# K and V of a hybrid decoder step as split single-pass tiles, with the scan, page loads and selection rounds rearranged around them

### What does this kernel compute?

```python
h = x + 0.5 * _swiglu(_rms_norm(x, g_ffn1), w_ffn1_in, w_ffn1_out)
hn = _rms_norm(h, g_mix)                      # 512 prompt rows + 8 x 4 sample rows, 1024 wide
u, q, k, v, qi, ki, wi, gs, ga = _mixer_proj(hn, w_in)   # u, q, k, v: 512 columns each
s5_y, s_re, s_im = _s5_branch(u, s0_re, s0_im, p)        # scan over time, then outputs and final states
# attention over the keys that the indexer selects
score = sum_h(wi[h] * relu(qi[h] @ ki.T))     # causal; prompt: 4 blocks of 128 queries
_, idx = top_k(score, 128)                    # sample: 256 of 1028, its past keys in pages
att = softmax(q @ k[idx].T + bias) @ v[idx]   # 8 heads of 64; sample k, v from cache pages
mixed = sigmoid(gs) * s5_y + sigmoid(ga) * (att @ w_att_proj)
h = h + mixed @ w_out
h = h + 0.5 * _swiglu(_rms_norm(h, g_ffn2), w_ffn2_in, w_ffn2_out)
return _rms_norm(h, g_final), k, v, ki, s_re, s_im       # for prompt and sample; all f32
```

### What does the change do?

K and V become eight split tiles of 128 features in the order high x high, high x low, low x high; each result is turned to token rows one tile later (the last one behind the first S5 outputs). The weight splits of these tiles stand between the scan's steps on VectorE. `hn_low` is made earlier on GpSimd. SyncE asks for q's last tile ahead of the four sample loads, issues 12 index pages between the weight loads, and asks for the second page group of step 1. The scan is signalled before the final states. The first prompt block's 16 selection rounds move into the index sums, and four rounds of the last block move behind two index page copies.

```diff
@@ -440,7 +441,7 @@
             n_ += cnt
         EV0 = 1
-        UQ = 8
+        UQ, KV = 16, 8
         SPLIT = UQ + 16
         HN_SPLIT, U_SPLIT, G_SPLIT = 4, 4, 4
         att_w_in = ((w_ready[0], sl_[0] + 16), (ga_in[0], 64), (w_ready[1], sl_[1] + 16), (ga_in[1], 64))
@@ -611,19 +612,26 @@
         MM0 = 1
         ALLT = n_
-        ACT_PAGES, POOL_PAGES = 6, 20
-        SP_PAGES = NB * NPAGE - 4 * ACT_PAGES - POOL_PAGES
+        ACT_PAGES, POOL_PAGES, SP_EARLY = 2, 20, 12
+        SP_PAGES = NB * NPAGE - KV * ACT_PAGES - POOL_PAGES
         def kidx_page(eng, i, landed="kidx_in"):
             pg = eng.value_load(pt_sb[0:1, bass.ds(i, 1)], min_val=0, max_val=t["cache_kidx"].shape[1] - 1)
             eng.dma_start(one(kidx, i), t["cache_kidx"][0][bass.ds(pg, 1), :, :].rearrange("a p d -> p (a d)")).then_inc(s[landed], 16)
-        def page_load(eng, first, src, g, c, i, r):
+        def page_load(eng, first, src, g, c, i, r, landed=None):
+            landed = landed or kv_in[first // 2][r]
             eng.wait_ge(s["kv_used"], i * 4 + (16 * c + 8 * g + r + 1))
             for k in range(first, first + 2):
                 pg = eng.value_load(pt_sb[0:1, bass.ds(i * 4 + (32 * g + 8 * k + r), 1)], min_val=0, max_val=src.shape[0] - 1)
-                eng.dma_start(kpage[r][k], src[bass.ds(pg, 1), :, :].rearrange("a p d -> p (a d)")).then_inc(kv_in[first // 2][r], 16)
+                eng.dma_start(kpage[r][k], src[bass.ds(pg, 1), :, :].rearrange("a p d -> p (a d)")).then_inc(landed, 16)
+        def page_landed(half, r, count):
+            if (half, r) != (1, 1):
+                return kv_in[half][r], 32 * count
+            return (kv_in[half][r], 32 * (count - 1)) if count > 1 else (s["second_step_in"], 32)
         def page_loads(eng, first):
@@ -635,7 +643,10 @@
                         for r in (1, 2):
                             eng.wait_ge(s["tbm_done"], 24 + 4 * r)
-                            page_load(eng, first, src, g, c, 0, r)
+                            if first == 0 or r == 2:
+                                page_load(eng, first, src, g, c, 0, r)
+                            if first == 0 and r == 1:
+                                page_load(eng, 2, src, g, c, 0, r, landed=s["second_step_in"])
                         eng.wait_ge(s["mm_done"], MM0 + ALLT)
                         page_load(eng, first, src, g, c, 0, 3)
                         for r in range(4):
@@ -702,10 +713,17 @@
             sp.wait_ge(s["zeroed"], 2)
             for k in range(CH):
                 sp.dma_start(uch[16 * k:16 * k + 16, :, 0:NC], scr_u[k].rearrange("q (g c) n -> c (q g) n", c=GC)).then_inc(s["u_in"], 16)
+            load_tile("q", 3, C_Q)
             for k in range(NS):
                 sp.dma_start(uch[64 + 16 * k:80 + 16 * k, :, NC:UC], scr_us[k].rearrange("q (g c) n -> c (q g) n", c=GC)).then_inc(s["u_in"], 16)
-            load_tile("q", 3, C_Q)
-            load("kv", (0, rows("w_in"), C_K, 256))
+            for i in range(KV):
+                load_tile("kv", i, C_K)
+                if i == 2:
+                    sp.wait_ge(s["chunk_inputs"], 4)
+                    sp.wait_ge(s["par_in"], 16 * PARAMS)
+                if i >= 2:
+                    for k in range(2):
+                        kidx_page(sp, 2 * (i - 2) + k)
             for g in range(2):
                 sp.dma_start(row_tok[:, g, :], t[f"row_tok{g}"]).then_inc(s["sample_const_in"], 16)
@@ -1110,17 +1126,21 @@
                 else:
                     pe.wait_ge(s["lag_kernels_out"], 2)
                     pe.wait_ge(s["rhs_high"], HN_SPLIT)
-                for p, (w, x) in enumerate(((slot_high[slot], h_high), (slot_low[slot], h_high), (slot_high[slot], u_low))):
-                    if p == 1:
+                low_first = tl < UQ - KV
+                terms = [(slot_high[slot], h_high), (slot_low[slot], h_high), (slot_high[slot], u_low if low_first else hn_low)]
+                for p, (w, x) in enumerate(terms if low_first else (terms[0], terms[2], terms[1])):
+                    if w is slot_low[slot]:
                         pe.wait_ge(s["low_by_dve"], tl + 1)
                     if p == 2 and tl == 0:
                         pe.wait_ge(s["rhs_low"], U_SPLIT)
+                    if p == 1 and tl == UQ - KV:
+                        pe.wait_ge(s["rhs_low"], U_SPLIT + HN_SPLIT)
                     for k in range(DK):
                         for h in range(2):
                             ins = pe.matmul(ps[:, 4 * slot + h, 0:HALF], w[:, P * k:P * k + P], x[:, k, h * HALF:(h + 1) * HALF],
                                             start=(p == 0 and k == 0), stop=(p == 2 and k == DK - 1), skip_group_check=True)
                 ins.then_inc(s["mm_done"], 1)
-            for tl in range(UQ):
+            for tl in range(UQ - KV):
                 linear_tile(tl)
                 if tl == 0:
                     turn_index_keys()
@@ -1142,37 +1162,24 @@
                 ins.then_inc(s["chunk_inputs"], 1)
             pe.wait_ge(s["chunk_inputs_out"], 4)
-            def turn_keys(j):
-                if j:
-                    pe.wait_ge(s["keys_out"], j)
-                for tt in range(5):
-                    m = P if tt < 4 else 32
-                    dst = ps[:, 3, P * tt:P * tt + P] if tt < 4 else ps[:, 7, 0:32]
-                    ins = pe.transpose(dst, ktok[0:m, tt, P * j:P * j + P], ident[0:m, 0:m])
-                ins.then_inc(s["keys_turned"], 1)
-            def kv_body(i, slot, n, ready):
-                pe.wait_ge(w_ready[slot], ready)
-                pe.wait_ge(s["evac"], n + (EV0 - 1))
-                if i == 2:
-                    pe.wait_ge(s["evac"], n + EV0)
-                w = wslot[:, slot, 0:2048].rearrange("p (k n) -> p k n", k=DK)
+            def turn_rows(i):
+                b = 4 * ((first_tile["kv"] + i) % 2) + 2
+                src = kT[:, i, :] if i < 4 else values_t[:, i % 2, :]
+                pe.wait_ge(s["evac"], EV0 + first_tile["kv"] + i + 1)
+                if i >= 2:
+                    pe.wait_ge(s["rows_out"], i - 1)
                 for tt in range(4):
-                    acc(ps[:, 4 * slot + tt // 2, 256 * (tt % 2):256 * (tt % 2) + 256],
-                        [(hn[:, k, tok_out(tt)], w[:, k, :]) for k in range(DK)])
-                    if i >= 2 and tt % 2:
-                        turn_keys(2 * i - 4 + tt // 2)
-                sample_cols(4 * slot + 2, lambda k, c: w[:, k, 64 * c:64 * c + 64]).then_inc(s["mm_done"], 1)
-            for i in range(4):
-                n = first_tile["kv"] + i
-                kv_body(i, n % 2, n, slot_base["kv"][n % 2] + 16 * (i // 2 + 1))
-            pe.wait_ge(s["evac"], EV0 + first_tile["gs"])
+                    pe.transpose(ps[:, b, P * tt:P * tt + P], src[:, P * tt:P * tt + P], ident[:])
+                pe.transpose(ps[0:32, b + 1, 0:P], src[:, SEQ:NT], ident[:]).then_inc(s["rows_turned"], 1)
+            for i in range(KV):
+                linear_tile(UQ - KV + i)
+                if i:
+                    turn_rows(i - 1)
             pe.wait_ge(s["toep_in"], 16 * 4 * CH)
-            pe.wait_ge(s["keys_out"], 4)
             pe.wait_ge(s["scan_done"], 1)
+            pe.wait_ge(s["evac"], EV0 + first_tile["kv"] + KV)
             def outputs(q4):
                 pair = ((2 * q4, slice(0, 64)), (2 * q4 + 1, slice(64, P)))
                 quad = [(4 * q4 + g2, P * g2) for g2 in range(4)]
@@ -1199,15 +1206,20 @@
                                        ybuf[:, j % 2, k, :, :].rearrange("p g i -> p (g i)"), ident[0:UC, 0:UC])
                 ins.then_inc(s["y_turn"], 1)
             for q4 in range(4):
+                if q4 == 1:
+                    pe.wait_ge(s["rows_out"], KV)
                 outputs(q4)
+                if q4 == 0:
+                    turn_rows(KV - 1)
                 if q4:
                     turn_outputs(q4 - 1)
             turn_outputs(3)
+            pe.wait_ge(s["scan_done"], 2)
             pe.wait_ge(s["y_turned"], 1)
             for c in range(2):
                 pe.transpose(ps[:, 0, P * c:P * c + P], fin_s[:, c, :, :].rearrange("p b g -> p (b g)"), ident[:])
                 ins = pe.transpose(ps[0:GP, 0, 256 + P * c:384 + P * c], fin_p[:, c, :], ident[:])
-            ins.then_inc(s["fin_mm"], 1)
+            ins.then_inc(s["y_turn"], 1)
             cols = [(0, 512), (512, 1024), (1024, NKEY)]
@@ -1369,7 +1381,7 @@
                 for j in parts:
                     if j == 0:
                         for half in range(2):
-                            pe.wait_ge(kv_in[half][i % 4], 32 * (n // 4 + 1))
+                            pe.wait_ge(*page_landed(half, i % 4, n // 4 + 1))
                         if n:
                             pe.wait_ge(s["k_out_act"], n)
                     if j == 2 and n:
@@ -1443,7 +1455,7 @@
                     pe.wait_ge(s["sample_probs_out"], g + 1)
                 b = VALUE_BANK[g]
                 for half in range(2):
```

(101 more changed lines are left out.)

### What does the profiler show before the change?

The page is one execution under the profiler, slowest core; times in us unless marked ns, Lnnn a source line. Parts: engine busy times, 40 slices in busy tenths (PEclk is TensorE's granted clock), DMA queues, the critical chain, the costliest instruction groups (busy, mean ns, idle before and its releaser), DMA issues.

```text
span 1386.4 us, 28612 instructions
## 1 busy us (share of the span) xinstructions
PE 1326.0 (96%) x11286; PEld 1253.6 (90%) x11286; DVE 828.8 (60%) x1392; ACT 550.5 (40%) x810; POOL 380.4 (27%) x501
## 2 busy tenths in 40 slices
PE   6999999999999998997999999999989999999996
PEld 5999999999997897884999888779989999999996
DVE  4355545565555346994998533236888648855864
ACT  4433222212234252124877634224644324522444
POOL 4124434367981501122557632200000000000000
PEclk8999999999999999998999999999999999999998
DMA  9758778877333473235222498973345436533431
GB/s 133 209 182 254 254 230 265 259 232 255 103 109 94 72 119 94 74 103 81 77 62 62 120 310 279 327 246 109 93 159 182 120 99 186 171 107 122 130 92 65
DMA packets 244673, 216.26 MB, mean 156 GB/s; under 512 B 32001, under 2 KB 203145, under 8 KB 244570
## 3 DMA queue, kind: packets, MB, share of 16 engines
q1 hardware_dynamic: 202272, 138.38, 34.1%
q0 software_dynamic: 21808, 66.12, 16.0%
q10 hardware_dynamic: 20490, 10.36, 3.5%
HBM read 182.22 MB, written 31.41 MB: 154 GB/s over the span
## 4 chain that ended last, share of the span: by engine, by line
PE 90%; DVE 3%; ACT 2%; DMA 1%; issue 1%; SPq 1%; ACTq 0%; POOL 0%; POOLq 0%; DVEq 0%
PE ps L836 32%; PE ps L930 16%; PE ps L980 10%; PE ps L814 6%; PE ps L1295 4%; PE ps L1418 4%; PE ps L1311 4%; PE ps L1120 3%; PE ps L1378 2%; PE ps L1492 1%; PE ps L1390 1%; PE ps L1072 1%; PE ps L1449 1%; PE ps L1326 1%; PE ps L1335 1%
## 5 line engine op out<-in xcount | busy, mean ns | idle before, releaser
L2226 DVE TENSOR_TENSOR w_low<-wraw,w_high 128x1024 fp32r<-128x1024 f32 (+1 forms) x121 | 150.2, 1243 | 142.2 <-ACT w_high L1556 126.4
L1556 ACT ACTIVATE w_high<-wraw 128x1024 fp32r<-128x1024 f32 x75 | 79.4, 1060 | 242.8 <-PE ps L836 239.4
L836 PE MATMUL ps<-hn_high,w_high 128*128 128x272 f32 x704 | 146.7, 290 | 2.9 <-DVE w_low L2226 2.9
L836 PE MATMUL ps<-hn_high,w_low 128*128 128x272 f32 x704 | 146.5, 290 | 0.0
L836 PE MATMUL ps<-hn_low,w_high 128*128 128x272 f32 x704 | 146.0, 289 | 0.0
L836 PEld LDWEIGHTS ps<-hn_high,w_high 128*128 128x128 f32 x704 | 111.7, 190 | 3.0 <-issue 3.0
L836 PEld LDWEIGHTS ps<-hn_low,w_high 128*128 128x128 f32 x704 | 111.6, 190 | 0.0
L836 PEld LDWEIGHTS ps<-hn_high,w_low 128*128 128x128 f32 x704 | 110.7, 190 | 0.0
L836 PE MATMUL ps<-act_high,w_high 128*128 128x272 f32 x464 | 96.6, 289 | 2.6 <-DVE act_low L2226 1.3
L836 PE MATMUL ps<-act_high,w_low 128*128 128x272 f32 x464 | 96.0, 288 | 0.0
L836 PE MATMUL ps<-act_low,w_high 128*128 128x272 f32 x464 | 95.8, 288 | 0.0
(11 more groups left out here) (451 smaller groups left out, 3140.2 us busy)
## 6 DMA issues: line engine op xcount, KB each, us to landing
wraw<-in_w_ffn_in SPq DMA_DIRECT2D x44, 512.0 KB, 5.5
wraw<-in_w_ffn_out SPq DMA_DIRECT2D x32, 512.0 KB, 4.4
sums_even<-in_w_ffn_in POOLq DMA_DIRECT2D x44, 256.0 KB, 4.3
scr_w<-sums_even POOLq DMA_DIRECT2D x44, 256.0 KB, 4.0
wfront<-scr_w SPq DMA_DIRECT2D x44, 256.0 KB, 3.4
wraw<-scr_w SPq DMA_DIRECT2D x44, 256.0 KB, 3.6
wfront<-in_w_ffn_in SPq DMA_DIRECT2D x33, 256.0 KB, 3.2
wraw<-in_w_ffn_in SPq DMA_DIRECT2D x33, 256.0 KB, 3.3
```

Of the source, the lines that this page charges most:

```text
L836: ins = pe.matmul(ps[:, bank + h, 0:HALF], a[:, k, :], x[:, lo_at(k) if x is x_lo else k, h * HALF:(h + 1) * HALF], start=(k == 0 and a is ...
L1556: act_e.activation(wh[:, j % 2, :, :], wraw[:, j, :, :], ACT.Copy).then_inc(s["hi_done"], 1)
L2226: return dve.tensor_tensor(o, a, b, op)
```

### How long did it take before?

| | |
|---|---|
| median of 3 runs | 1390.2 us (1388.04 to 1395.67) |
| profiled execution, its time and span | 1388.08 us, 1386.4 us |
| granted TensorE clock, mean | 0.978 |
| PE busy | 1326.0 us (96%) |
| DVE, ACT, POOL busy | 828.8, 550.5, 380.4 us |
| PE's share of the chain that ended last | 90% |
| K and V tiles on PE | 536.68 to 601.86 us |
| S5 scan on DVE | 536.80 to 578.47 us |
| one weight split on DVE (128x1024) | 1.24 us |
| one selection round on DVE, 256 wide | 0.98 us |

### Faster or slower?

The edit saved 1.4% of the run time.

The changed kernel takes 1373.55 us (median of 4 runs, 1372.15 to 1373.98), against 1392.93 us (1388.04 to 1398.79) for the kernel before beside it: ratio 0.9857, 95% interval 0.9814 to 0.9901, so 1.0 to 1.9% faster. The two profiled executions lie closer together, 1373.98 and 1388.08 us: 14.1 us. The kernel before scatters more (1385.6 to 1397.2 us in 18 further runs), and its profiled execution was among its faster ones. What the traces explain is the 14.1 us.

What follows compares the result with a forecast made beforehand. The prediction took TensorE to bound the kernel, with 90% of the chain that ended last. Gains of 11.7 - 0.6 + 2.8 + 4 = 17.9 us, less 1.9 for stalls, gave 16 us: 1374 us, 8 in 10 between 1368 and 1382.

Steps and rivals of the forecast that it cites:

- K,V block, forecast at 55.4 us: On TensorE, eight tiles, seven turns and one eviction would take 55.4 us in place of 67.1, 11.7 us less.
- 1.9 us aside for stalls of the weight supply: In the sum of gains, 1.9 us was deducted for small stalls of the tight weight supply.
- 6.8 us from a tile's request to its high half: Weight supply: issue 1.7, landing 4.06 and high half 1.06 make 6.8 us, against 7.5 until TensorE wants the tile.
- the feared way to no gain: Index pages between weight loads delay each tile's landing by 2 us; with a late K page the time is 1386 us.
- The scan doesn't hold the outputs: Before the S5 outputs, VectorE's scan would signal near 585 us, ahead of the last K,V tile ending near 588.
- The rounds go into idle time: 16 selection rounds fill VectorE's idle gaps of the logits stage; four fit behind index pages, where it waited 6.2 us.
- 2.8 us from q's last weight tile: Asking ahead of the sample loads takes 5.3 us out of SyncE's path, saving the 2.8 us TensorE waited there.
- 4 us from the K page: SyncE asking for the second page group removes most of the 4.9 us wait for a K page, counted as 4.
- not by 0.6: At the S5 outputs, the eighth turn, now inside them, gives back 0.6 us of the gain.

### Why the prediction of 1374 us came true, and which of its steps didn't

**The main cause of the gain.** K and V took TensorE 67.1 us as four plain f32 tiles and take 53.0 us as eight split tiles with seven turns: 14.0 us less, and the two profiled executions are 14.1 us apart, with the other stretches cancelling out. Of the 14.0 us, 11.3 are the products: a plain tile of 256 features cost 15.05 us with its sample rows, and two split tiles 12.2. About 3 us more are waits: 2.0 and 1.9 us for ScalarE's copies before, 0.32 for VectorE and 0.26 for ScalarE after. This comes through only because 20 selection rounds left VectorE's way. With the rounds put back behind the scan, and all else as changed, TensorE stood 17.0 us at the index pages waiting for VectorE and the kernel took 1389.3 us, 0.2% below the kernel before with an interval that includes no gain. With everything but the K,V tiles it took 1383.5 us, 0.6% below, and VectorE idled 27.9 us in one wait. Together they bring 1.4%. From the kernel with everything but the K,V tiles to the whole change the medians, taken on separate occasions, fall by 10.0 us. The traces give nearly the same, 9.8: 14.0 at the K,V block, less 1.6 us lost at the S5 outputs and 2.6 at the second u tile.

**K,V block, forecast at 55.4 us: right, and 2.4 us too long.** The forecast took 6.26 us for a tile and 0.61 for a turn, which are the times of one that stands alone. Back to back a tile costs 6.1 and a turn 0.46, as the next one begins before the last matmul's end, and the outputs began 0.5 us after the last turn where 1.0 was forecast. The forecast also set 1.9 us aside for stalls of the weight supply, with 6.8 us from a tile's request to its high half; the block had one wait, of 0.32 us, and that for VectorE. A tile asked for at 550.85 us had its high half at 555.92, 5.1 us later, and TensorE took it at 557.68. The 6.8 held 1.7 us for issuing the load, which took 0.4 at the median. Nor did the index pages issued between the loads delay them, the feared way to no gain: they landed after 3.9 us at the median, 4.0 before.

**The scan doesn't hold the outputs: right, but not with the slack forecast.** It was to signal near 585 us, 3 us ahead of the last tile. It ended at 590.2, with the last tile at 590.8. With the outputs made to wait for the final states as well, TensorE waited 1.87 us there in place of 0.26. The forecast had the scan begin 3 us sooner than before; it began 1.8 us later, because the stage ahead of it had grown.

**The rounds go into idle time: right for most, and undersold.** The forecast called this a filling of gaps and gave it no price. It is what the gain hangs on: 16 rounds of 0.98 us and the 4 of the last block would have come on top of about 10 us of new weight splits, at a point where VectorE had only 2.3 us in hand before and TensorE now arrives 11 us sooner. The four of the last block were to fit where VectorE waited 6.2 us for TensorE, and they didn't quite: ahead of the prompt attention TensorE now waits 3.3 us for VectorE, 1.6 before and 1.6 with the rounds put back.

**2.8 us from q's last weight tile: the step that failed.** The forecast took the 5.3 us of SyncE's issue time ahead of this load as what kept TensorE waiting. TensorE's wait only fell from 2.8 to 1.8 us, because the load took 8.7 us to land, where the median of these loads is 3.9. The DMA engines show as full from 511 to 523 us, with the u loads: 7,968 of the 11,730 packets moved between 505 and 535 us are under 512 B. The Trainium skill, DMA: Bandwidth & Descriptors, "Why small descriptors are slow", says that each packet has a fixed cost of its own; the trace agrees in so far as these full engines moved 108 to 144 GB/s for most of the stretch, and more only at its two ends, up to 328. With the order put back in the changed kernel the wait was 3.8 us in the one execution of it, 2.0 more than with the new order, and slower matmuls behind it cost another 1.5. But five other executions with the new order showed waits of 1.7 to 2.7 us, two of them with slow matmuls behind, so the new order is worth 1 to 2 us and not 2.8.

**GpSimd's earlier work: the term that was left out.** The forecast gave no price to making `hn_low` beside the first u tiles. Its four operations ran from 471 to 482 us, three of 2.5 us and one of 3.5. VectorE's first weight split, in that time, took 3.55 us in place of 1.23; the index keys behind it came late, and TensorE stood 2.27 us in place of 0.72. Then the granted clock, 1.00 there before, was 0.69 between 480 and 484 us and 0.88 in the next 4, and the tile took 1.5 us longer. In all the second tile ended 2.6 us later against the start of the first, more than the q load gave back. The wait was 2.1 to 2.5 us in all five traces with the early `hn_low`, and 0.7 in the three without. With these operations moved two tiles later the split took 1.23 us and the wait was 0.72 us, but three index sums beside them took 5.78 us in place of 1.66. The Trainium skill, SBUF — State Buffer, "Who interferes with whom", has this: a VectorE instruction with two SBUF inputs contends with a GpSimd instruction that reads SBUF, the port pair that the two share is an exclusive lock, and the order of issue decides who is blocked. The trace agrees on both sides. The split that met these operations grew by 2.3 us, where one of them is 2.5 us long, and the GpSimd operation that was issued at 478.5 us, while the split's own 1.2 us still had to run (it ended at 479.6), took 3.5.

**4 us from the K page: right.** The stretch from the first K page to the first V step is 4.2 us shorter. With the request back on GpSimd, TensorE waited 4.6 us for a K page again and the stretch took 68.7 us, against 65.1 in the changed kernel and 69.3 before. The time of that kernel, 1373.8 us, doesn't separate it from the changed one.

So the total was right partly by luck, because errors offset each other. Against the 16 us forecast, K,V brought 2.3 us more and the 1.9 us set aside weren't needed, but the u and q stage grew by 1.6 us where it was to shrink by 2.8, 4.4 us the wrong way, the outputs grew by 1.6 us and not by 0.6, the K page gave 0.2 more, and the stretches without a forecast cost 0.9 us. That is 14.1. The forecast counted its 16 us from a kernel before of 1390.2 us. Between the medians the difference is 19.4 us (1392.9 before), between the profiled executions 14.1 (1388.1 before), on either side of 16; where the kernel before loses the rest in its slower runs was not traced.

### What carries over to other kernels?

When TensorE's sequence is shortened in one stretch, add up the other engines over the same stretch, with the work that the change gives them, up to the next point where TensorE needs them: here a cut of 14 us needed 22 us of VectorE's work to move away, and by the medians 19.4 us of gain became 2.6 without the move and 8.4 without the cut. A load asked for earlier gains only what the DMA engines have free at that moment; read their share and packet sizes there, not the queue's issue time. And before work is moved to an idle GpSimd, look at which of VectorE's operations on SBUF will run beside it: here a weight split, the index sums and the scaling ahead of them were held up.

### What wasn't expected of the hardware

- One VectorE split of 128x1024 took 3.55 us in place of 1.23 beside GpSimd's f32 subtractions, and three index sums 5.78 in place of 1.66 when those subtractions were put beside them. GpSimd was held up too: one of its subtractions took 3.48 us in place of 2.5.
- A short wait can cost TensorE twice, and its length alone doesn't decide it. After 2.27 us of idle the granted clock averaged 0.69 of 2.4 GHz over the next 4 us, so a part of them ran at the lower level of 1.2 GHz; after 3.8 us, in another run, it averaged 0.57, and in the run with `hn_low` later also 0.57 after two gaps of 0.97 and 0.25 us. After 2.8 us in the kernel before, 2.7 with the rounds put back, and 1.8 after, the matmuls ran at full speed (2.27 us for the first group). What tells these cases apart the runs don't show.
- The same 512 KB load landed in 3.8 us, or in 8.7 behind eight loads made of small packets.
